# Loads, row products and stores in another order, one routed head ahead of the dots, and two levels of differences on GpSimd

## The chip, the cores and the metric

The kernel runs on one core of one Trainium2 chip. The core has five engines that run their own programs: TensorE (PE: matrix products), VectorE (DVE), ScalarE (ACT), GpSimd (POOL; it also issues the gathers) and SyncE (SP; its queue issues all other loads and stores, in the order of its program). They meet at semaphores. The metric is the device time of one execution in microseconds.

## The reference

Two layers of a trunk with 640 tokens of width 1024: 512 of a sample and 128 of a prompt, as blocks 0 to 3 and block 4 of 128 tokens each. Cut to what matters:

```python
for layer in range(2):
    mods = silu(c) @ ada_w + ada_b                 # six rows of 1024 for each group
    h = x * (1 + mods[1]) + mods[0]                # "modulate"
    proj = h @ w_in
    # three two-way scans over the tokens: gated delta, retention, HGRN
    o = [delta(proj, state), retention(proj, state), hgrn(proj, state)]
    x = layernorm(ALPHA * x + mods[2] * (merge(o) @ w_out)) * g1 + b1
    h2 = x * (1 + mods[4]) + mods[3]
    # experts: 8 heads, each routes a token to 16 of 16384 rows: 128 rows of each table
    idx, gate = top16(top16(q1 @ k1) + top16(q2 @ k2))
    f = sum_j gelu(h2 . peer_u[idx_j]) * gate_j * peer_v[idx_j]
    x = layernorm(ALPHA * x + mods[5] * f) * g2 + b2
```

All of it is in float32. The last x is the output; the states after the prompt's scans are outputs too.

## The kernel before, in words

Each engine's program is written out by hand, and the order of its instructions is the order of the code that writes them; semaphores that count the steps of a stage (`Marks`) hold an engine until another one has done a named step. SyncE's program, the code that begins with `first_slabs`, sets the order of all loads and stores.

A layer runs in stages over the five blocks. The first one (`mods1`) makes four chunks of 512 columns of the modulation rows in layer 0 (`row_chunk`, line 780, from slabs of 2 MB of `ada_w`), adds a bias (`row_sum`, L1676), stores them to `mod_scratch`, reads them back over all partitions (L473), modulates (L1680, L1682) and transposes to features (L791). Further row chunks are made in the scans' turns ("late chunks"), `IN_TURN` says how many in each. Then come the delta scan, retention and the HGRN scan (`hg`). A turn of `hg` takes one block through seven levels: for each, differences of cumulated gates (`differences`, L1993), an exponential on ScalarE (L1515), a product with q on VectorE (L2012) and with k on GpSimd (L2322), and on TensorE the products of the level (L1103), from which `scores` copies a masked part (L2000).

The branches are merged, projected (L1166) and added to x for blocks 3 and 4 (group A), and queries for the experts are made (L1194, L1179). Then the experts take the blocks in the order 3, 4, 0, 1, 2, so e = 0 is block 3. For each, GpSimd gathers 128 rows of `peer_u` (L2367) and VectorE takes 128 dots (L2213, `dots`); then 128 rows of `peer_v`, 96 added on TensorE (L1223) and 32 on VectorE (L2241, `sums`). Gathered rows go into a ring: 8 rows for e = 0 and 1, 21 after. `dots` can run steps of something else behind each dot: in e = 0 it is the routing of block 3's heads (28 steps a head, `route_step`, L2076 to L2147) and the merge of group B (blocks 0 to 2), in e = 1 the end of block 3 (`finish`) and group B's residual (`residual`, L1716 to L1729: mix, layernorm, `hm`, `h`), later `finish` of the block before. The step `h` of `residual` waits for the store of x of its block (`xb_stored`).

Of the kernel before, what the change touches and what calls it, by code (L numbers as in the profile page):

```python
# [20 lines left out]
P = 128  # L21
# [129 lines left out]
def trunk_program(nc, A, plan, debug=None):  # L151
    ctx = ExitStack()
    with ctx:
# [89 lines left out]
        xb_stored = sem("xb_stored")  # L243
# [8 lines left out]
        params_loaded = sem("params_loaded")  # L252
        states_loaded = sem("states_loaded")
# [18 lines left out]
        def csem(name):  # L272
# [23 lines left out]
            layer_done, ctx_zeroed, dot_done, axpy_done, diag_ready, rows_added, routed, scored, params_loaded, states_loaded, x_loaded,  # L296
            states_stored, early_bias_loaded, row_product, row_summed, rows_stored, mods_1_loaded, mods_a_loaded, mods_b_loaded, mods_e_loaded, xa_loaded, xa_stored, xb_loaded,
            xb_stored, xe_loaded, xe_stored, ln_a_loaded, ln_b_loaded, ln_e_loaded]
# [11 lines left out]
        def slabs_of_layer(l):  # L310
# [4 lines left out]
            for i in range(EARLY if l == 0 else 0):  # L315
                declare(("row", i), "ada", CHUNKS[l][i][1] * 512, f"s{i % 2}", layer=CHUNKS[l][i][0])
# [112 lines left out]
        def _(sp):  # L429
# [20 lines left out]
            sp.dma_start(x_dram[0:NS], A["x_sample"].rearrange("a (b p) d -> (a b) p d", p=P)).then_inc(copied, 16)  # L450
            sp.dma_start(x_dram[NS:NB], A["x_prompt"].rearrange("a (b p) d -> (a b) p d", p=P)).then_inc(copied, 16)
# [24 lines left out]
            def load_expert_block(l, e):  # L476
# [3 lines left out]
                load_mod(l, MODE, 5, 0 if b < NS else 1, mods_e_loaded)  # L480

            def store_expert_block(e):
# [5 lines left out]
                sp.dma_start(x_dram[b], XE).then_inc(xe_stored, 16)  # L488
                sp.dma_start(y, XE).then_inc(xe_stored, 16)

            def store_resid_block(b):

                sp.wait_ge(resid["B"].dve.sem, resid["B"].dve.value(("xb", b)))
                sp.dma_start(x_dram[b], XR["B"][:, b, :]).then_inc(xb_stored, 16)

            for l in range(DEPTH):
                names = slab_names[l]
                setup.join(sp)
                first = names.index(("dn", 0))

                def load_mods_1():
                    for q in (0, 1):
                        for g in range(GROUPS):
                            load_mod(l, MOD[:, q, g, :], q, g, mods_1_loaded)
                sp.dma_start(rows[0:60, :], A["dn_conv_w"][bass.ds(l, 1)].rearrange("a k (b p) -> (a k b) p", p=P)).then_inc(params_loaded, 16)
# [4 lines left out]
                sp.dma_start(wba[:, :, :], slab_src("in", l)[:, :, C_BA:C_BA + 16], allow_slow_non_contiguous=True).then_inc(params_loaded, 16)  # L510
                if l == 0:
                    sp.wait_ge(copied, 32)
                sp.dma_start(X, x_dram.rearrange("b p d -> p b d")).then_inc(x_loaded, 16)
                if l > 0:
                    load_mods_1()
                    load_slab(l, names[0])
                    load_slab(l, names[1])
# [5 lines left out]
                if l == 0:  # L523
                    for name in names[2:first + 2]:
                        load_slab(l, name)
                    sp.wait_ge(row_summed, EARLY)
                    sp.dma_start(mod_dram[0, :, 0:EARLY * 512], EARLY_ROWS).then_inc(rows_stored, 16)
                    sp.wait_ge(rows_stored, 16)
                    load_mods_1()
# [20 lines left out]
                hgo.join(sp)  # L550
                sp.dma_start(XR["A"], x_dram[3:5].rearrange("b p d -> p b d")).then_inc(xa_loaded, 16)
# [28 lines left out]
                store_expert_block(0)  # L580
# [5 lines left out]
                for e in range(1, NB):  # L586
                    sp.wait_ge(xe_stored, 32 * e)
                    if e == 2:
                        sp.wait_ge(xb_stored, 48)
                    load_expert_block(l, e)  # L590
                    store_expert_block(e)
# [1817 lines left out]
```

## Time and profile before

| what | value |
|---|---|
| time, median of 3 runs | 6471.75 us (6470.97 to 6485.54) |
| the profiled execution | 6502.23 us, its span 6500.40 |
| granted TensorE clock, mean | 0.868 of full speed |
| busy: TensorE, VectorE, GpSimd, ScalarE | 73%, 62%, 47%, 19% of the span |
| bytes moved | 1628.23 MB, mean 250 GB/s |

The busy shares are means over stages with different limits: TensorE is busy nearly throughout the products ahead of the scans and in the merge, VectorE and GpSimd in the experts, where the transfers run near 400 GB/s in many of the page's 40 slices. What an edit is worth has to be read in its own stage.

### The profile page before, as it was taken

To read this page: it belongs to the slowest core of one execution; us is meant where nothing else is said; L and a number is where in the kernel's file an instruction comes from. 1 tells how busy PE (TensorE), PEld (TensorE's weight loads), DVE (VectorE), ACT (ScalarE), POOL (GpSimd) and SP (SyncE) were. 2 spreads that over 40 slices of the span, in tenths; PEclk is the share of its full clock that TensorE was granted. 3 is DMA by queue.
4 is the path that set the end of the run, shared out by engine and by line. 5 is a ranking of instruction groups with operands and counts; after the bars stand their busy time and mean duration, and the time that the engine had idled before them with its cause. 6 is when DMAs were issued, how large, how long until landed. Compare 5 with 4: busy or idle time off the path is not lost. (4 is left out here: it accounts for less than half of the span.)

```text
span 6500.4 us, 53698 instructions
## 1 busy us (share of the span) xinstructions
PE 4738.0 (73%) x18289; PEld 2806.8 (43%) x18289; DVE 4029.9 (62%) x8153; ACT 1250.4 (19%) x2552; POOL 3075.3 (47%) x2828
## 2 busy tenths in 40 slices
PE   6999898998765718090979999889979564553628
PEld 3795644764323303040448946557534221221203
DVE  2561446159778696969235613661886887879682
ACT  1531142110211102020234312421011111110101
POOL 0000013027767777777700000220577677777775
PEclk8999999999887859595989999999989787776859
DMA  4001122469999999999920011125799899999997
GB/s 162 27 1 39 39 70 99 172 224 337 393 343 369 376 408 385 406 397 390 411 107 27 1 52 37 68 85 191 297 363 378 314 374 387 405 377 401 375 413 320
DMA packets 507384, 1628.23 MB, mean 250 GB/s; under 512 B 48336, under 2 KB 60774, under 8 KB 506934
## 3 DMA queue, kind: packets, MB, share of 16 engines
q0 software_dynamic: 368640, 1342.34, 53.4%
q1 hardware_dynamic: 138474, 282.46, 12.2%
q8 instruction: 149, 2.44, 0.2%
q14 instruction: 121, 0.99, 0.0%
HBM read 1605.65 MB, written 21.59 MB: 250 GB/s over the span
## 5 line engine op out<-in xcount | busy, mean ns | idle before, releaser
L1223 PE MATMUL ps<-slab,arena 128*128 128x512 f32 x896 | 402.7, 605 | 626.0 <-ACT arena L1589 623.2
L1223 PE MATMUL ps<-states,arena 128*128 128x512 f32 x1104 | 505.0, 606 | 216.5 <-ACT arena L1589 203.9
L1589 ACT ACTIVATE arena<-consts,arena 128x128 f32<-128x128 f32 x960 | 378.1, 401 | 1219.4 <-PE ps L1223 1215.1
L772 PE MATMUL ps<-hT,slab 128*128 128x512 f32 (+1 forms) x2048 | 566.0, 438 | 6.1 <-DVE arena L1751 6.1
L2367 POOL DMA_INDIRECT arena<-in_peer_u,peer_idxs x400 | 482.0, 1205 | 181.2 <-issue 98.2
L1223 PE MATMUL ps<-arena 128*128 128x512 f32 x1200 | 535.2, 594 | 13.5 <-DMA arena<-in_peer_v,peer_idxs 11.3
L1223 PEld LDWEIGHTS ps<-slab,arena 128*128 128x128 f32 x896 | 172.8, 194 | 849.6 <-issue 845.9
L2213 DVE CUSTOM_DVE_ANT_0 arena<-arena 128x1024 f32<-128x1024 f32 x400 | 494.9, 1245 | 35.7 <-DMA arena<-in_peer_u,peer_idxs 32.9
L1223 PE MATMUL ps<-hT,arena 128*128 128x512 f32 x544 | 245.4, 603 | 353.7 <-ACT arena L1589 353.0
L2322 POOL TENSOR_TENSOR slab<-slab,arena 128x256 f32<-128x256 f32 x140 | 163.8, 1194 | 689.3 <-ACT slab L1515 689.3
L2367 POOL DMA_INDIRECT states<-in_peer_u,peer_idxs x300 | 356.4, 1188 | 265.9 <-PE ps L1179 149.0
L2367 POOL DMA_INDIRECT arena<-in_peer_v,peer_idxs x400 | 415.4, 1038 | 124.7 <-issue 101.7
L1143 PE MATMUL ps<-hT,slab 128*128 128x256 f32 (+1 forms) x1536 | 436.3, 438 | 3.0 <-DVE arena L1751 3.0
L1223 PEld LDWEIGHTS ps<-states,arena 128*128 128x128 f32 x1104 | 211.2, 194 | 497.1 <-issue 484.7
L772 PEld LDWEIGHTS ps<-hT,slab 128*128 128x128 f32 x2048 | 313.9, 193 | 256.9 <-issue 256.9
L2294 POOL TENSOR_TENSOR arena<-arena,consts 128x512 f32<-128x512 f32 x20 | 25.8, 1310 | 831.1 <-DVE arena L1833 831.1
L2213 DVE CUSTOM_DVE_ANT_0 states<-states,arena 128x1024 f32<-128x1024 f32 x300 | 370.1, 1237 | 56.7 <-DMA states<-in_peer_u,peer_idxs 50.7
L2213 DVE CUSTOM_DVE_ANT_0 slab<-slab,arena 128x1024 f32<-128x1024 f32 x296 | 361.8, 1224 | 31.6 <-DMA slab<-in_peer_u,peer_idxs 20.6
L2367 POOL DMA_INDIRECT states<-in_peer_v,peer_idxs x300 | 312.5, 1042 | 113.2 <-issue 71.7
L1223 PEld LDWEIGHTS ps<-arena 128*128 128x128 f32 x1200 | 224.8, 190 | 310.7 <-issue 296.1
L2367 POOL DMA_INDIRECT slab<-in_peer_u,peer_idxs x296 | 312.8, 1057 | 90.2 <-issue 89.6
L1143 PEld LDWEIGHTS ps<-hT,slab 128*128 128x128 f32 x1536 | 296.9, 193 | 127.3 <-issue 6.1
(317 smaller groups left out, 8973.1 us busy)
## 6 DMA issues: line engine op xcount, KB each, us to landing
slab<-in_w_in SPq DMA_DIRECT2D x50, 2048.0 KB, 7.8
slab<-in_ada_w SPq DMA_DIRECT2D x24, 2048.0 KB, 8.3
arena<-in_w_branch SPq DMA_DIRECT2D x24, 1024.0 KB, 10.4
arena<-mod_scratch SPq DMA_DIRECT2D x36, 512.0 KB, 9.0
slab<-in_w_out SPq DMA_DIRECT2D x8, 2048.0 KB, 12.1
slab<-in_peer_wq SPq DMA_DIRECT2D x6, 2048.0 KB, 20.9
x_scratch<-arena SPq DMA_DIRECT2D x16, 512.0 KB, 5.7
arena<-in_peer_u,peer_idxs POOLq DMA_INDIRECT x400, 6.6
```

The costliest lines, as they stand in the source:

```text
L772: last = mm(bank(i0 + c, part), wt[:, k, c * P:(c + 1) * P], hT[:, k, t0:t0 + tn], start=(k == 0), stop=(k == KC - 1))
L1143: last = mm(ps[i % 2][:, 0:tn], slab_at(l, ("merge", g, m, hf))[:, k, c * P:(c + 1) * P], hT[:, k, t0:t0 + tn], start=(k == 0), stop=(k == ...
L1223: last = mm(ps[4 + half][:, :], diag[i % DIAGS], row(e, 1, j)[:, 512 * half:512 * half + 512], start=(i == 0), stop=(j == PE_SLOTS[-1]))
L1589: fn(diag[i % DIAGS], C["ident"], ACT.Copy, scale=PK["coef"][:, j:j + 1]).then_inc(diag_ready, 1)
L2213: v.tensor_tensor_reduce(out=row(e, 0, j), in0=row(e, 0, j), in1=h_block(e), scale=1.0, scalar=0.0, op0=ALU.mult, op1=ALU.add, accum_out=P ...
L2294: dn.pool.mark(g_.tensor_tensor(U["GRm"], U["GRm"], bc_mid(C[f"neg{d}"], H), ALU.add), ("GRm", d, n))
L2322: hg.pool.mark(g_.tensor_tensor(x, x, halves4(HG["k"][:, H * d:H * d + H, block_cols(n, d)], lv, d), ALU.mult), ("XK", lv, d, n))
L2367: g_.indirect_dma_start(out=row(e, table, j), out_offset=None, in_=rows_of, in_offset=bass.IndirectOffsetOnAxis(ap=PKU["idxs"][:, e * SLOT ...
```

## The change

It does five things. (1) Layer 0 loads the third row slab into another buffer at the start and x straight from the inputs; the rows are stored as soon as they are made, ahead of the slabs for the delta scan, and read back; x is copied to `x_scratch` later. In both layers the small transposes of parameters (`rowsT`) go behind the feature transposes, and in layer 1 x and the modulation rows load first. (2) An expert block is stored once, to `x_scratch` in layer 0 and to the output in layer 1; the modulation row for it loads for e below 3 only. (3) In `hg` the differences of levels 5 and 6 go from VectorE to GpSimd (`pool_differences`, ahead of its products of levels 3 and 4), late chunks move from levels 1 and 3 to 2 and 4, and the state update from level 5 to 6. (4) In group B's residual, `h` of a block comes after the layernorm of the next block (`finish_h`), with a semaphore of its own for each store. (5) One head instead of two is routed ahead of the dots; the first seven dots of e = 0 take four steps beside them instead of two, in e = 1 steps begin behind the seventh dot, and later behind the fifth.

```diff
@@ slabs and the first loads
-                declare(("row", i), "ada", CHUNKS[l][i][1] * 512, f"s{i % 2}", layer=CHUNKS[l][i][0])
+                declare(("row", i), "ada", CHUNKS[l][i][1] * 512, ("s0", "s1", "a", "s0")[i], layer=CHUNKS[l][i][0])
...
                 load_slab(0, ("row", 1))
+                load_slab(0, ("row", 2))
...
-            sp.dma_start(x_dram[0:NS], A["x_sample"].rearrange("a (b p) d -> (a b) p d", p=P)).then_inc(copied, 16)
-            sp.dma_start(x_dram[NS:NB], A["x_prompt"].rearrange("a (b p) d -> (a b) p d", p=P)).then_inc(copied, 16)
+            sp.dma_start(X[:, 0:NS, :], A["x_sample"].rearrange("a (b p) d -> p (a b) d", p=P)).then_inc(x_loaded, 16)
...
-                sp.dma_start(x_dram[b], XE).then_inc(xe_stored, 16)
-                sp.dma_start(y, XE).then_inc(xe_stored, 16)
+                sp.dma_start(x_dram[b] if l < DEPTH - 1 else y, XE).then_inc(xe_stored, 16)
...
+                if l == 0:
+                    load_slab(0, ("row", 3))
+                else:
+                    sp.dma_start(X, x_dram.rearrange("b p d -> p b d")).then_inc(x_loaded, 16)
...
@@ TensorE, mods1
-                pe.wait_ge(params_loaded, 96)
-                mods1.pe.mark(nc.tensor.transpose(ps[3][:, 0:63], rows[0:63, :], C["ident"][0:63, 0:63]), "rowsT")
                 if l == 0:
                     for i in range(EARLY):
                         row_chunk(l, i, ps[4 + i])
                 for b in range(NB):
                     to_features(mods1, b, b - 1 if b else None, HTOK[:, b, :])
+                pe.wait_ge(params_loaded, 80)
+                mods1.pe.mark(nc.tensor.transpose(ps[3][:, 0:63], rows[0:63, :], C["ident"][0:63, 0:63]), "rowsT")
@@ hg
-                        if lv in (1, 3):
-                            late_chunk(n, 1 if lv == 1 else 2)
+                        if lv in (2, 4):
+                            late_chunk(n, lv // 2)
...
-                        if lv == 5:
+                        if lv == 6:
                             pe.wait_ge(row_summed, chunk_no(l, n, IN_TURN[l][n]))
...
+                def pool_differences(n, lv):
+                    s = 1 << lv
+                    for d in DIRS:
+                        G = nodes(HG["G"][:, H * d:H * d + H, block_cols(n, d)], lv)
+                        ref = s - 1 if d == 0 else s
+                        w(hg.pe, ("A", lv - 4, d, n))
+                        hg.pool.mark(g_.tensor_tensor(nodes(HGU[d]["XX"][:, lv % 4], lv), G,
+                                                      G[:, :, :, ref:ref + 1].broadcast_to([P, H, P // (2 * s), 2 * s]), ALU.subtract), ("D", lv, d, n))
+
                 def hg_turn(n):
                     for lv in range(LEVELS):
+                        if lv + 2 in POOL_LEVELS:
+                            pool_differences(n, lv + 2)
@@ residual
                     yield from layernorm(st, xb, b, LNG[g])
+                    if i and g == "B":
+                        finish_h(i - 1)
+                        yield
...
-                    if g == "B":
-                        dve.wait_ge(xb_stored, 16 * (i + 1))
-                    st.dve.mark(tt(h, hm, mods[:, 1, :], ALU.add), ("h", b))
+                    if g == "A":
+                        finish_h(i)
+                        yield
+                if g == "B":
+                    for _ in range(4):
+                        yield
+                    finish_h(len(BLOCKS[g]) - 1)
                     yield
@@ experts
-                for _ in routing(0, 0, 2):
+                for _ in routing(0, 0, 1):
...
-                dots(0, routing(0, 2, R_HEADS), lambda j: 2, (100, 122, 124, 126))
+                dots(0, routing(0, 1, R_HEADS), lambda j: 4 if j < 7 else 2, (100, 122, 124, 126))
...
-                dots(1, finish_and_residual(), lambda j: 1, (0, 30, 32, 34))
+                dots(1, finish_and_residual(), lambda j: 1 if j >= 6 else 0, (0, 30, 32, 34))
...
-                    dots(e, finish(e - 1), lambda j: 1, (0, 30, 32, 34))
+                    dots(e, finish(e - 1), lambda j: 1 if j >= 4 else 0, (0, 30, 32, 34))
```

At the start of the program SyncE's loads stood like this before (`slab` and `arena` are buffers on the chip; `in_w_in` is the slab for the delta scan, and wba a small piece of the same weights):

```order
L434 DMA slab<-in_ada_w 128x8x512 x2
L440 DMA arena<-in_ada_b 2x2048
L449 DMA arena<-in_masks 128x1792
L450 DMA x_scratch<-in_x_sample 32x16384
L451 DMA x_scratch<-in_x_prompt 16x8192
...
L510 DMA wba<-in_w_in 128x8x16
L513 DMA arena<-x_scratch 128x5x1024
...
L434 DMA slab<-in_ada_w 128x8x512 x2
L434 DMA slab<-in_w_in 128x8x512 x2
L527 DMA mod_scratch<-arena 2x2048
L473 DMA arena<-mod_scratch 128x1024 x4
```

And now:

```order
L435 DMA slab<-in_ada_w 128x8x512 x2
L435 DMA arena<-in_ada_w 128x8x512
L442 DMA arena<-in_ada_b 2x2048
L451 DMA arena<-in_masks 128x1792
L452 DMA arena<-in_x_sample 128x4x1024
L453 DMA arena<-in_x_prompt 128x1024
L435 DMA slab<-in_ada_w 128x8x512
...
L519 DMA wba<-in_w_in 128x8x16
L522 DMA mod_scratch<-arena 2x2048
L476 DMA arena<-mod_scratch 128x1024 x4
L435 DMA slab<-in_w_in 128x8x512 x2
```

The third row slab stands ahead of the masks, and the rows' store ahead of the two slabs for the delta scan.

VectorE's program where routing meets the first dot of e = 0 (a dot is the L2213 pair, L2242 after the change), before:

```order
L2147 CAST peer_idxs<-arena 128x16
L2150 ISA
L2213 ISA states,arena<-states,arena 128x1024
L2213 ISA arena 128x1
L2076 MAX arena<-arena 128x8
L2213 ISA states,arena<-states,arena 128x1024
```

And now, where the cast is that of the first head and not of the second:

```order
L2176 CAST peer_idxs<-arena 128x16
L2179 ISA
L2242 ISA states,arena<-states,arena 128x1024
L2242 ISA arena 128x1
L2105 MAX arena<-arena 128x8
L2108 MAX_INDEX peer_ti<-arena 128x8
L2109 MATCH_REPLACE arena<-arena 128x128
L2112 MAX arena<-arena 128x8
L2242 ISA states,arena<-states,arena 128x1024
```

Four routing steps now stand between the first two dots.

## Rows read from the trace of the kernel before

**Rows 1.** Timeline, layer 0's start: start us, us, engine, line, operation; idle before.
```profile
20.18 1.09 DVE L1644 CAST level_mask<-arena 128x1792 uint8<-128x1792 f32 x1 [20.18 <-DMA arena<-in_masks]
22.93 0.06 DVE L1664 MEMSET small<- 128x1 f32 x1
29.15 0.34 PE L819 MATMUL ps<-consts,rows 63*128 63x63 f32 x1 [21.38 <-DMA wba<-in_w_in]
29.42 15.61 PE L780 MATMUL ps<-slab,small 128*2 128x512 f32 x32
46.87 13.90 PE L780 MATMUL ps<-slab,small 128*2 128x512 f32 x32 [1.84 <-DMA slab<-in_ada_w]
61.58 0.26 SPq L527 DMA_DIRECT2D mod_scratch<-arena  x1
77.82 1.23 DVE L1680 TENSOR_TENSOR arena<-arena 128x1024 f32<-128x1024 f32 x1 [16.27 <-DMA arena<-mod_scratch]
```
**Rows 2.** Waits of SyncE's queue: us in total, times, longest us.
```profile
SPq L456 <- DMA mod_scratch<-mod_row: 48.4, 16, 4.7
SPq L473 <- DMA mod_scratch<-arena: 6.8, 1, 6.8
SPq L596 <- DMA out_y_sample<-arena: 5.9, 2, 3.0
```
**Rows 3.** Timeline, SyncE's queue at layer 1's start.
```profile
3288.52 0.36 SPq L505 DMA_DIRECT2D rows<-in_dn_conv_w  x1
3291.06 0.58 SPq L513 DMA_DIRECT2D arena<-x_scratch  x1
```
**Rows 4.** HGRN turn without chunks, layer 1 (timeline); GpSimd's L2294 from groups: total, mean ns.
```profile
4316.80 2.35 DVE L1993 TENSOR_TENSOR slab<-arena 128x512 f32<-128x512 f32 x2
4327.16 1.28 DVE L1993 TENSOR_TENSOR slab<-arena 128x512 f32<-128x512 f32 x2
4316.44 2.16 POOL L2322 TENSOR_TENSOR slab<-slab,arena 128x256 f32<-128x256 f32 x2 [3.17 <-ACT slab L1515]
4329.99 5.89 PE L1103 MATMUL ps<-slab 128*128 128x128 f32 x48
L2294 POOL TENSOR_TENSOR arena<-arena,consts 128x512 f32<-128x512 f32 x20 | 25.8, 1310 | 831.1 <-DVE arena L1833 831.1
```
**Rows 5.** Windows, e = 0 (PE, PEld, DVE, ACT, POOL busy; PEclk, DMA, GB/s); L2367 alone.
```profile
4604.90:4763.20 158.30, 140.56 (x418) 80.23 (x416) 154.74 (x404) 9.33 (x19) 109.47 (x91) 0.97 0.96 355
4763.20:4834.30 71.10, 50.50 (x39) 0.86 0.95 348
```
**Rows 6.** Windows, dots of e = 2 in layer 1.
```profile
5427.00:5605.00 178.00, 7.51 (x22) 4.66 (x20) 167.13 (x276) 6.25 (x12) 138.07 (x132) 0.53 1.01 394
```
**Rows 7.** Windows, the first loads.
```profile
8.00:12.00 4.00, 0.00 (x0) 0.00 (x0) 0.00 (x0) 2.61 (x3) 0.00 (x0) 1.00 1.05 397
```
**Rows 8.** Timeline, first gather and first dot of e = 0, layer 1.
```profile
4576.30 0.29 DVE L2076 MAX8 arena<-arena 128x8 f32<-128x128 f32 x1 [0.18 <-DVE peer_idxs L2147]
4586.63 0.18 DVE L2147 CAST peer_idxs<-arena 128x16 uint32<-128x16 f32 x1
4596.44 1.22 DVE L2213 CUSTOM_DVE_ANT_0 states<-states,arena 128x1024 f32<-128x1024 f32 x1 [9.64 <-DMA states<-in_peer_u,peer_idxs]
4588.98 0.97 POOL L2367 DMA_INDIRECT states<-in_peer_u,peer_idxs  x1 [74.40 <-PE ps L1179]
```
**Rows 9.** Group B's residual, layer 1: timeline; then DMA issues of 5085 to 5140.
```profile
5071.34 1.22 DVE L1729 TENSOR_TENSOR arena<-arena 128x1024 f32<-128x1024 f32 x1 [2.42 <-DMA x_scratch<-arena]
5097.31 1.23 DVE L1729 TENSOR_TENSOR arena<-arena 128x1024 f32<-128x1024 f32 x1 [2.08 <-DMA x_scratch<-arena]
5129.54 1.22 DVE L1729 TENSOR_TENSOR arena<-arena 128x1024 f32<-128x1024 f32 x1 [8.61 <-DMA x_scratch<-arena]
5074.38 15.68 PE L1166 MATMUL ps<-slab,arena 128*128 128x512 f32 x32
slab<-in_peer_wq SPq DMA_DIRECT2D x2, 2048.0 KB, 27.5
```

More of the change, by code:

```diff
@@ L242, in trunk_program @@
         xb_loaded = sem("xb_loaded")
-        xb_stored = sem("xb_stored")
+        xb_stored = [sem(f"xb_stored{b}") for b in BLOCKS["B"]]
         xe_loaded = sem("xe_loaded")
@@ L523, in _ @@
                 if l == 0:
[L524 to L529, printed above, removed]
+                    sp.dma_start(x_dram[0:NS], A["x_sample"].rearrange("a (b p) d -> (a b) p d", p=P)).then_inc(copied, 16)
+                    sp.dma_start(x_dram[NS:NB], A["x_prompt"].rearrange("a (b p) d -> (a b) p d", p=P)).then_inc(copied, 16)
                 late = chunk_no(l, 0, 0)
@@ L586, in _ @@
                 for e in range(1, NB):
[L587 removed]
+                    sp.wait_ge(xe_stored, 16 * e)
                     if e == 2:
[L589 removed]
+                        for stored_block in xb_stored:
+                            sp.wait_ge(stored_block, 16)
                     load_expert_block(l, e)
[L591 to L592 removed]
+                    store_expert_block(l, e)
+                sp.wait_ge(xe_stored, 16 * NB)
                 sp.wait_ge(states_stored, 96)
@@ L1326, in _ @@
                 setup.join(act)
+                for b in range(NB):
+                    evac_hT(mods1, b)
                 w(mods1.pe, "rowsT")
                 mods1.act.mark(fn(rowsT, ps[3][:, 0:63], ACT.Copy), "rowsT")
-                act.wait_ge(params_loaded, 96)
+                act.wait_ge(params_loaded, 80)
                 mods1.act.mark(fn(aexp, vec24[:, 0:8], ACT.Exp), "aexp")
                 mods1.act.mark(fn(rt_lg, vec24[:, 16:24], ACT.Exp), "lgexp")
-                for b in range(NB):
-                    evac_hT(mods1, b)
                 mods1.join(act)
@@ L1771, in _ @@
                 setup.join(dve)
-                w(mods1.act, "rowsT")
+                if l == 0:
+                    for i in range(EARLY):
+                        row_sum(l, i, ps[4 + i])
+                dve.wait_ge(x_loaded, 32 if l == 0 else 16)
+                dve.wait_ge(mods_1_loaded, 64)
+                for b in range(NB):
+                    modulate(mods1, b)
                 mods1.dve.mark(v.tensor_copy(lb_cur, lb_all[:, bass.ds(l, 1), :].rearrange("p a h -> p (a h)")), "lb")
@@ L1775, in _ @@
                 mods1.dve.mark(ts(lb_one, lb_cur, -1.0, 1.0, ALU.mult, ALU.add), "lb1m")
-                if l == 0:
-                    for i in range(EARLY):
-                        row_sum(l, i, ps[4 + i])
-                dve.wait_ge(x_loaded, 16)
-                dve.wait_ge(mods_1_loaded, 64)
-                for b in range(NB):
-                    modulate(mods1, b)
                 mods1.join(dve)
@@ L2005, in hg_levels @@
                     for lv in range(LEVELS):
-                        if lv + 2 < LEVELS:
+                        if lv + 2 not in POOL_LEVELS and lv + 2 < LEVELS:
                             differences(n, lv + 2)
@@ L2023, in hg_levels @@
                                 hg.dve.mark(tt(U["qg"], U["eG"], HG["q"][:, :, block_cols(n, d)], ALU.mult), ("qg", d, n))
-                        if lv % 2 == 1 and lv // 2 < IN_TURN[l][n]:
-                            row_sum(l, chunk_no(l, n, lv // 2), ps[(3, 7, 3)[lv // 2]])
+                        for i, after in enumerate((1, 4, 6)):
+                            if lv == after and i < IN_TURN[l][n]:
+                                row_sum(l, chunk_no(l, n, i), ps[(3, 7, 3)[i]])
                     scores(n, LEVELS - 1)
```

52 lines of the change are left out of this document (35 added, 17 removed).

## The prediction

> **What bounds the kernel now.** I read the busy shares and the 40 slices first: TensorE is the busiest engine and still idles for a quarter of the span, so no engine is the bound throughout, and each stage has to be read by itself. Next came windows by stage, the timeline at each place that the change touches, and the waits of SyncE's queue.
>
> *Start of a layer.* Before layer 0 the clock runs on one thing at a time. The masks are in at 20.18 us and setup ends at 22.99. TensorE, though, waits 21.38 us in all until wba, the last of the small loads, is in at 29.15; then it makes four row products, the third after a wait of 1.84 for its slab. The rows are stored from 61.58, read back, and the first modulation starts at 77.82 [rows 1]. SyncE stands 6.8 us on that store, while its sixteen later stores of one row each wait 48.4/16 = 3.0 us [rows 2]. In layer 1 X is asked for at 3291.06, behind six small loads, the first at 3288.52 [rows 3].
>
> *HGRN scan.* Here VectorE and TensorE alternate. In the last turn of layer 1, which holds no row products, VectorE has no idle time in the middle of a turn, but TensorE from 4329.99 on does three levels in one run of 5.89 us [rows 4].
>
> *Experts.* In block 0's dot phase VectorE is the bound at first: 154.74 us busy of 158.30, 80 dots, 1.98 us per dot with two routing steps beside it; in the tail behind it 39 gathers take 71.10 us, or 1.82 each [rows 5]. In the dot phases of the last three blocks the transfers are the bound: DMA share 1.01 at 394 GB/s, with GpSimd busy 138.07 of 178.00 [rows 6].
>
> **The change part by part.** The sum is against the profiled execution (6502.23 us, 30.5 above the median of the three timed runs, 0.47%); the terms are small differences, so they are put on the median unscaled.
>
> *A. Layer 0's start.* Row 2's slab (2.1 MB) now loads ahead of the masks. At the 397 GB/s of this stretch [rows 7] it pushes them by 5.3 us, to 25.5; with the 22.99 - 20.18 = 2.8 us that setup takes behind the masks TensorE's products start near 28.3 instead of 29.42. Four chunks without the wait of 1.84 then end about 3.1 us earlier than before. The row store no longer has the 4 MB of the two delta slabs ahead of it on the queues: its wait goes from 6.8 to the 3.0 of other row stores, -3.8. The read-back to the first modulation (77.82 - 61.58 - 0.26 - 6.8 = 9.2 us) I leave as it is. The small transpose that has been moved behind the feature transposes costs 0.34 plus its copy, +0.6. Sum -6.3; -9 if the read-back is faster too, -3 if the store stays slow.
>
> *B. Layer 1's start.* The load of X and the mod rows are issued ahead of the six small loads: X at 3288.5 instead of 3291.06, so -2.6, and +0.6 for the transpose, -2 (-4 to 0).
>
> *C. One store per expert block instead of two.* At a layer's end SyncE waits 3.0 us for the last one [rows 2]. A store less gives its issue of some 0.4 us and part of the landing: -1 per layer, -2 (-4 to 0). The other stores and the last two blocks' mod loads are hidden by the dot phases.
>
> *D. The HGRN scan.* The differences of levels 5 and 6 leave VectorE: two pairs of 1.28 us per turn, ten turns, at most 25.6 us. On GpSimd no such operation is in the trace; the nearest is another two-operand one on 128x512 at 1.31 us each [rows 4], against 0.64 on VectorE, so four make 5.2 us per turn on an engine with long idle times. Where no row product lies in the turn, TensorE's run of three levels is what ends it, and the differences' place on GpSimd (each needs level n-4's product) comes no earlier than before: gain 0. In turns with three chunks, VectorE has those 2.56 us in its chain and the chunks lie elsewhere; I take -1 each for the four such turns (two in layer 0, two in layer 1), the two-chunk turns at 0: -4. The ends are -25.6 (all of it on the path) and +27 (the rival below).
>
> At this place a rule of the Trainium skill bears on the change. Two VectorE differences took 2.35 us at 4316.80 instead of 1.28, while GpSimd ran two products of its own from 4316.44 for 2.16 [rows 4]. The page "SBUF — State Buffer", section "Who interferes with whom", says that VectorE and GpSimd share one pair of ports as an exclusive lock, held for a whole instruction. The row is in line with it; by the rule every GpSimd difference would stop VectorE, and the term would be +27 instead of -4.
>
> *E. Routing.* The second head ahead of the dots takes VectorE from 4576.30 to 4586.81, 10.5 us. But the first gather starts at 4588.98 and was released by TensorE's query products, after 74.40 us of waiting, not by routing; the first dot waits 9.64 us more for its row to land [rows 8]. So this head was hidden, and the change puts its 28 steps beside the first seven dots. A dot itself is 1.22 us, so a step is (1.98 - 1.22)/2 = 0.38 and a dot with four steps 2.74. The dots now: 7 x 2.74 = 19.2, then the same 84 dots with two steps, and in the tail 7 gathers fewer, 32 x 1.82 = 58.3 instead of 71.1. That is 19.2 + 58.3 - 71.1 = +6.4 per layer, **+13**. Bounds: 0 where the tail swallows it, +21 where none of the 10.5 is hidden. No reason excludes a gain if the first gather comes earlier, but TensorE's release is unchanged.
>
> *F. Residual of blocks 0 to 2.* Now `h` of a block waits until x has been stored, 2.42, 2.08 and 8.61 us: 13.1 us of VectorE standing still with the dots queued behind it [rows 9]. The third is longest because the store is queued behind the two query slabs (4 MB, 27.5 us to landing). Deferring `h` lets dots run instead. But TensorE makes the features of block 0 before the products of block 2, and these features need `h(0)`. That moves from 5071.34 to where the next layernorm is done, about 5090; the products of block 2 take 15.68 us, so their first half is there at about 5101 and VectorE wants it at 5094: a new wait of 7, and 4 more on the second half, less than either because a dot or two lies between. With 1 us left of the third, some 10.6 of 13.1 come back elsewhere: -2.5 per layer (the same three waits stand in layer 0), **-5**. If the products come in time it is -27; if the ring of eight rows also runs dry, +8.
>
> *G. Experts 2 to 4.* `finish` starts four dots later. There the transfers are the bound [rows 6], and rows are freed a little earlier; -1 (-16 to 0).
>
> Sum: -6.3 - 2 - 2 - 4 + 13 - 5 - 1 = -7.3, or 6471.75 - 7.3 = **6464 us**.
>
> **Rivals.** *The residual's stalls go for good* and routing is swallowed by the tail. For it: ten or so dots could run in the place of the waits, and the dots' tail is paced by gathers, not by VectorE [rows 5]. Against it: the product of block 2 follows the features of block 0 on TensorE. F -27 instead of -5 and E at 0 instead of +13 give 6464 - 35 = 6429; F alone gives 6442. *GpSimd locks VectorE out* (the other sign): ten turns, four differences of 1.3 us each, 52 us of standing still less the 25.6 that VectorE no longer does, +27 in place of -4, so 6464 + 31 = 6495. It decides from the point where more than half of GpSimd's time falls on VectorE's work. For it stands the 2.35 us; against it, VectorE waits for TensorE in turns with chunks, where a lock costs nothing. *Routing wholly exposed*: E +21, 6472, no change. *The starts don't move*: A and B at 0, 6473, no change.
>
> **How the numbers follow.** My forecast and its two neighbours that don't leave the 0.3% (19.4 us, about what this measurement can tell from no change) hold 0.54; the first rival 0.32, counted as faster; the lock 0.14, slower. The likeliest case by itself lies between 6450 and 6476 (A to C at their ends, E from 0 to +21). The range reaches to the first rival with both parts, and short of the full lock: 6430 to 6490.
>
> **What would show it.** After the change: the first modulation near 71.5 us instead of 77.82; a store wait of about 3 us; the two GpSimd differences at about 1.3 us each and VectorE's own operations of the same stretch not longer (longer: the lock); the first dot of block 0 still some 7.5 us after the first gather, and seven dots of 2.7 us behind it; in the residual no wait for the stores, but one of TensorE's products of block 2 of about 7 us. I am wrong if that last wait is missing, if the first gather of block 0 starts before 4588.98 by more than the starts have moved, or if the dots of blocks 3 and 4 are bound by something that `finish` frees.

## The result: slower by half a per cent

The changed kernel takes 6508.41 us (median of 9 runs, 6491.44 to 6525.49), the one before 6475.96 beside it (9 runs, 6462.18 to 6489.85): a ratio of 1.0049, 95% interval 1.0035 to 1.0063. That is some 32 us slower, where 7 us less were forecast. The profiled execution took 6525.49 us (span 6523.7, clock 0.865). Both profiles are of executions slower than their kernel's median (by 17 us here, by 26 before), so a length read from one profile is one draw.

The start of layer 0 went as forecast, and a little better. Timeline of the changed kernel, which answers to [rows 1], then the wait of SyncE's queue that answers to [rows 2]:

```profile
25.19 1.09 DVE L1654 CAST level_mask<-arena 128x1792 uint8<-128x1792 f32 x1 [25.19 <-DMA arena<-in_masks]
28.28 16.12 PE L789 MATMUL ps<-slab,small 128*2 128x512 f32 x32 [20.53 <-DVE small L1674]
58.95 0.26 SPq L522 DMA_DIRECT2D mod_scratch<-arena  x1
69.84 1.23 DVE L1690 TENSOR_TENSOR arena<-arena 128x1024 f32<-128x1024 f32 x1 [10.93 <-DMA arena<-mod_scratch]
```
```profile
SPq L476 <- DMA mod_scratch<-arena: 1.4, 1, 1.4
```

Masks at 25.19 (25.5 forecast), products from 28.28 (28.3), the store's wait 1.4 instead of 6.8 (3.0 forecast), the first modulation 8.0 us earlier than in [rows 1].

Block 3's dots (e = 0) start with a gather that waits for TensorE as before [rows 8]. First the timeline of the changed kernel (first gather, first dot, eighth dot), then windows over the 128 gathers of `peer_u` of e = 0 in layer 1 (GpSimd busy, its gathers, TensorE clock, DMA share, GB/s), of the changed kernel and the one before:

```profile
4598.20 0.97 POOL L2407 DMA_INDIRECT states<-in_peer_u,peer_idxs  x1 [75.29 <-PE ps L1189]
4605.77 1.23 DVE L2242 CUSTOM_DVE_ANT_0 states<-states,arena 128x1024 f32<-128x1024 f32 x1 [20.43 <-DMA states<-in_peer_u,peer_idxs]
4624.50 1.23 DVE L2242 CUSTOM_DVE_ANT_0 arena<-arena 128x1024 f32<-128x1024 f32 x1 [0.22 <-DVE peer_idxs L2176]
```
```profile
4598.20:4847.77 249.57, 163.88 (x128) 0.93 0.94 344
```
```profile
4588.98:4830.07 241.09, 160.99 (x128) 0.95 0.96 356
```

VectorE now idles for 20.43 us ahead of the first dot, and the phase is 8.5 us longer (10.0 in layer 0). In the residual [rows 9] no wait for a store is left; in its place are the two on TensorE's products of block 2:

```profile
5120.83 0.69 DVE L1737 TENSOR_TENSOR arena<-ps,arena 128x512 f32<-128x512 f32 x1 [6.93 <-PE ps L1176]
5127.69 0.69 DVE L1737 TENSOR_TENSOR arena<-ps,arena 128x512 f32<-128x512 f32 x1 [3.29 <-PE ps L1176]
5112.29 15.37 PE L1176 MATMUL ps<-slab,arena 128*128 128x512 f32 x32
```

Where the time went shows in the dot phases of the last blocks, which the forecast had put at -1. Windows over the gathers of `peer_u`, columns as above: the changed kernel's e = 2, 3 and 4 of layer 1, then e = 3 and 4 of the kernel before.

```profile
5424.15:5600.87 176.72, 138.02 (x128) 0.53 1.00 391
5770.69:5960.59 189.90, 151.20 (x128) 0.54 0.97 359
6133.40:6319.28 185.88, 147.18 (x128) 0.52 0.97 366
```
```profile
5769.13:5945.02 175.89, 137.18 (x128) 0.54 1.00 393
6119.05:6293.21 174.16, 135.47 (x128) 0.53 1.01 395
```

e = 3 and 4 are 14.0 and 11.7 us longer (7.2 and 6.0 in layer 0), 39 us in all, e = 2 only 2.3 each. DMA's share of busy time stays near 1, but it moves 359 GB/s instead of 393. What lies behind it shows in single instructions (GpSimd, then VectorE without the short read of the sum behind each dot). First in step, the kernel before in its e = 3:

```profile
5877.65 0.99 POOL L2367 DMA_INDIRECT mod_row<-in_peer_u,peer_idxs  x1 [0.30 <-issue]
5878.95 0.97 POOL L2367 DMA_INDIRECT arena<-in_peer_u,peer_idxs  x1 [0.30 <-issue]
...
5877.88 1.23 DVE L2213 CUSTOM_DVE_ANT_0 hT<-hT,arena 128x1024 f32<-128x1024 f32 x1
5879.15 1.23 DVE L2213 CUSTOM_DVE_ANT_0 hT<-hT,arena 128x1024 f32<-128x1024 f32 x1
```

Then the changed kernel's e = 3:

```profile
5877.66 0.95 POOL L2407 DMA_INDIRECT hT<-in_peer_u,peer_idxs  x1 [0.30 <-issue]
5878.92 1.33 POOL L2407 DMA_INDIRECT hT<-in_peer_u,peer_idxs  x1 [0.30 <-issue]
5880.56 1.62 POOL L2407 DMA_INDIRECT states<-in_peer_u,peer_idxs  x1 [0.30 <-issue]
5882.49 0.98 POOL L2407 DMA_INDIRECT states<-in_peer_u,peer_idxs  x1 [0.30 <-issue]
...
5876.58 1.23 DVE L2242 CUSTOM_DVE_ANT_0 slab<-slab,arena 128x1024 f32<-128x1024 f32 x1
5878.22 1.22 DVE L2242 CUSTOM_DVE_ANT_0 slab<-slab,arena 128x1024 f32<-128x1024 f32 x1 [0.40 <-DMA slab<-in_peer_u,peer_idxs]
5880.15 1.23 DVE L2242 CUSTOM_DVE_ANT_0 hT<-hT,arena 128x1024 f32<-128x1024 f32 x1 [0.70 <-DMA hT<-in_peer_u,peer_idxs]
5881.44 1.22 DVE L2242 CUSTOM_DVE_ANT_0 hT<-hT,arena 128x1024 f32<-128x1024 f32 x1
```

In step, a dot starts about 0.2 us behind a gather's start and is all but done when the next gather starts; a gather then takes 0.95 to 0.99 (the two before, and the first and the last of the four). In the changed kernel a row comes 0.40 late, the dot is still in its middle when the next gather starts, and this one ends 5880.25 - 5879.44 = 0.81 us behind the dot's end, at 1.33 instead of 0.97; the same follows at 1.62.

This holds throughout. In the phases of e = 2 to 4 of all nineteen profiles of this document 2930 gathers take over 1.1 us, and each of them ends 0.78 to 0.84 us behind the end of the VectorE operation (mostly a dot) that ran when it started. They are 13 to 22 of the 128 in every phase under 178 us and 29 to 63 in every one over 180. GpSimd waits for nothing else: 0.30 us stand ahead of each gather, so a phase lasts 127 such pauses (38.7 us) and the gathers' own time, 137.2 + 38.7 = 175.9 us in the kernel before (e = 3, layer 1) and 151.2 + 38.7 = 189.9 in the changed one. What a held gather loses is lost for good, for none takes under 0.93. Rows also land sooner where the phase is slow. DMA views over e = 4 of the kernel before and e = 3 of the changed one (packets; then issues and their median us to landing):

```profile
DMA packets 18874, 68.74 MB, mean 395 GB/s; under 512 B 2097, under 2 KB 2097, under 8 KB 18871
...
slab<-in_peer_u,peer_idxs POOLq DMA_INDIRECT x48, 7.7
```
```profile
DMA packets 18725, 68.19 MB, mean 359 GB/s; under 512 B 2083, under 2 KB 2083, under 8 KB 18722
...
slab<-in_peer_u,peer_idxs POOLq DMA_INDIRECT x50, 6.3
```

6.3 us to landing and not 7.7: here the rows are not slower, fewer of them are under way at a time. Over all profiles, though, a phase's median is 6.1 to 6.6 us in those over 180 us and 6.5 to 10.2 in those under 178, half of the latter (38 of 78) at 6.5 or 6.6: a long time to landing was seen in short phases alone, a short one in both kinds.

### The profile page after: what moved, and what is told of

Its sections match the earlier page's. It is cut to its first block and busy times, and to the rows that moved or that the text cites. A ratio compares the mean times of both kernels' runs of the same rounds, so it can differ in the third digit from the quotient of the medians.

```text
span 6523.7 us, 53699 instructions
## 1 busy us (share of the span) xinstructions
PE 4733.8 (73%) x18289; PEld 2816.4 (43%) x18289; DVE 4030.0 (62%) x8113; ACT 1250.0 (19%) x2552; POOL 3140.8 (48%) x2868
## 5 line engine op out<-in xcount | busy, mean ns | idle before, releaser
L2242 DVE CUSTOM_DVE_ANT_0 arena<-arena 128x1024 f32<-128x1024 f32 x400 | 491.7, 1236 | 31.5 <-DMA arena<-in_peer_u,peer_idxs 27.6
L2362 POOL TENSOR_TENSOR slab<-slab,arena 128x256 f32<-128x256 f32 x140 | 140.4, 1029 | 585.3 <-ACT slab L1525 585.2
L2242 DVE CUSTOM_DVE_ANT_0 states<-states,arena 128x1024 f32<-128x1024 f32 x300 | 368.9, 1232 | 81.0 <-DMA states<-in_peer_u,peer_idxs 76.0
L2242 DVE CUSTOM_DVE_ANT_0 slab<-slab,arena 128x1024 f32<-128x1024 f32 x296 | 360.5, 1224 | 43.9 <-DMA slab<-in_peer_u,peer_idxs 34.2
L2407 POOL DMA_INDIRECT slab<-in_peer_u,peer_idxs x296 | 333.7, 1127 | 90.2 <-issue 89.9
```

Of the source, the lines that this page charges most:

```text
L2242: v.tensor_tensor_reduce(out=row(e, 0, j), in0=row(e, 0, j), in1=h_block(e), scale=1.0, scalar=0.0, op0=ALU.mult, op1=ALU.add, accum_out=P ...
L2362: hg.pool.mark(g_.tensor_tensor(x, x, halves4(HG["k"][:, H * d:H * d + H, block_cols(n, d)], lv, d), ALU.mult), ("XK", lv, d, n))
L2407: g_.indirect_dma_start(out=row(e, table, j), out_offset=None, in_=rows_of, in_offset=bass.IndirectOffsetOnAxis(ap=PKU["idxs"][:, e * SLOT ...
```

## The experiments

Three things differ in e = 3 and 4: `finish` is later, a store is gone, and the modulation row isn't loaded. The first four runs undo one at a time, and the single head of e = 0. Code cuts here leave out the waits and semaphore counts that go with them; ratios are to the kernel before, with their 95% intervals.

**The row for every e.**
```diff
-                if e < 3:
-                    load_mod(l, MODE, 5, 0 if b < NS else 1, mods_e_loaded)
+                load_mod(l, MODE, 5, 0 if b < NS else 1, mods_e_loaded)
```


> The changed kernel, but the modulation row for the expert blocks loads again for e = 3 and 4 too (one load of 512 KB more per block, and the wait for it). In the profile of the changed kernel the gathers of peer_u for e = 3 and 4 take 181 to 189 us a phase instead of 174 to 175, those of e = 2, where the row still loads, 176. Theory 'too little backlog' (fewer bytes beside the gathers leave the queue with fewer rows under way, the dots then fall on the next gather's start): the four phases of e = 3 and 4 go back to about 176 us and the kernel gains 25 to 35 us on the changed one, a ratio to before near 1.000 instead of 1.005. Rival 'late finish' (steps of finish from the fifth dot on are what does it): nothing changes, ratio near 1.005, phases of e = 3 and 4 still 181 us or more.

Measured: 1.0005 (0.9992 to 1.0019). Windows of e = 3 and 4, layer 1:
```profile
5734.74:5908.41 173.67, 134.96 (x128) 0.54 0.99 390
6080.92:6254.07 173.15, 134.44 (x128) 0.53 1.01 395
```
The ratio falls by 0.0044, some 28 us (16 to 41), with 512 KB more to move per block. Leaving out this load alone carries most of the loss.

**`finish` from the first dot.** `lambda j: 1 if j >= 4 else 0` became `lambda j: 1` for e from 2 on.

> The changed kernel, but finish of the block before takes its steps from the first dot on in e = 2, 3 and 4, as before the change. Theory 'too little backlog': phases of e = 3 and 4 stay at 181 us or more, ratio near 1.005. Rival 'late finish': the six phases of e = 2 to 4 go back to 174 or 175 us, about 35 to 40 us are gained, ratio 0.999 to 1.000.

Measured: 1.0050 (1.0032 to 1.0067); two of the four phases at 180 us. The late finish is not the cause.

**Two stores again.**
```diff
-                sp.dma_start(x_dram[b] if l < DEPTH - 1 else y, XE).then_inc(xe_stored, 16)
+                sp.dma_start(x_dram[b], XE).then_inc(xe_stored, 16)
+                sp.dma_start(y, XE).then_inc(xe_stored, 16)
```


> The changed kernel, but every expert block is stored twice again (to x_scratch and to the output; 512 KB more beside the gathers of each block from e = 1 on). Theory 'too little backlog': one load's worth of bytes is back in each phase, so e = 3 and 4 look like e = 2 of the changed kernel, 176 us, and e = 2 goes to 174; 25 to 40 us gained, ratio 0.999 to 1.001. If only the load of the modulation row counts and not the bytes, or in the rival 'late finish': no change, ratio near 1.005.

Measured: 1.0029 (1.0012 to 1.0045), three of the four phases at 184 to 190 us. Bytes as such don't do it; the interval touches that of the changed kernel, so a small gain is neither shown nor excluded.

**Two heads ahead of the dots.**
```diff
-                for _ in routing(0, 0, 1):
+                for _ in routing(0, 0, 2):
-                dots(0, routing(0, 1, R_HEADS), lambda j: 4 if j < 7 else 2, (100, 122, 124, 126))
+                dots(0, routing(0, 2, R_HEADS), lambda j: 2, (100, 122, 124, 126))
```


> The changed kernel, but two heads are routed ahead of the dots again and the dots of e = 0 take two steps throughout. In the profile the gathers of peer_u of e = 0 take 251 and 250 us in the changed kernel and 241 in the one before. If routing costs what these phases show, they go back to 241 us and 17 to 19 us are gained: ratio 1.002. If the longer phase has another reason (merge steps, the clock), it stays at 250 and the ratio at 1.005.

Measured: gathers of e = 0 in 242.1 and 241.6 us, as expected; the ratio 1.0042 (1.0026 to 1.0059) misses the 1.002 that was expected: beside the chance of the later phases it is too blunt for 17 us.

Next: what does the load do? One idea was that it makes VectorE late once, so that rows lie ready.

**Work on VectorE, and one part alone.** A reduction of the row ahead of dots 24 to 26 in e = 3 and 4:
```diff
+                        if e > 2 and j in PAD_AT:
+                            ex[e].dve.mark(v.tensor_reduce(PK["dot"][:, j:j + 1], row(e, 0, j), AX.X, ALU.add), ("pad", j))
+                            w(ex[e].dve, ("pad", j))
```


> The changed kernel with work added: in e = 3 and 4, ahead of the dots 24, 25 and 26, VectorE also sums the row that it is about to take (a reduction over 128x1024, about 1.2 us each, its result overwritten). No byte is moved more. Theory 'no landed row in reserve' (in a good phase a dot starts 0.21 us behind a gather and a row lands before it is wanted; where rows land just in time each late row delays the dot, and the gather that can only get under way at a dot's end; the load of the modulation row helped because it delayed the dots once, behind the gathers): the pad makes the same reserve, the dots run 7.5 us or more behind their gathers instead of 6.2, the phases of e = 3 and 4 go from 181 to 189 us to 177 or less, and the kernel gains 15 to 30 us although it does 14 us more on VectorE: ratio 1.000 to 1.0025. Rival 'the load's bytes in the queues': no gain, phases of 181 us or more, ratio 1.005 or above.

Measured: 1.0071 (1.0046 to 1.0097), phases of e = 3 and 4 of 187 to 200 us. The idea falls in this form.

The kernel before with `if e < 3:` ahead of the load, and nothing else:

> The kernel before with one part of the change alone: the modulation row for the expert blocks loads for e below 3 only. If this load is the whole of the loss: phases of e = 3 and 4 of 180 us or more instead of 174 to 175, ratio 1.004 to 1.006. If it needs the single store or the late finish beside it: ratio 1.000 to 1.002.

Measured: 1.0023 (1.0003 to 1.0042); e = 3 stays at 175 us, e = 4 takes 194 and 188 in its one profile. So this part alone costs time, by the ratio about half of the loss (2 to 27 us).

**The load and two heads.** Both edits above in the changed kernel.

> The changed kernel with the modulation row loaded for every e and two heads routed ahead of the dots. What is left of the change: the starts (8 to 12 us), the residual, the scan's differences, one store. By the stages of the profiles: 8 to 12 from the starts, some 20 from the residual, less the finish from the fifth dot on: ratio 0.995 to 0.998. If the two heads are worth nothing over several executions, as the ratio of the run with two heads alone has it (1.0042 beside 1.0049): 1.000.

Measured: 0.9983 (0.9968 to 0.9998), with one phase of 189.65 us: the load makes the slow phase rare, not impossible. Against the row for every e alone (1.0005) the two heads are worth 14 us (1 to 27).

**The residual alone,** in the kernel before:
```diff
+                    if i and g == "B":
+                        finish_h(i - 1)
+                        yield
-                    if g == "B":
-                        dve.wait_ge(xb_stored, 16 * (i + 1))
-                    st.dve.mark(tt(h, hm, mods[:, 1, :], ALU.add), ("h", b))
```


> The kernel before with one part of the change alone: in the residual of blocks 0 to 2, h of a block comes after the layernorm of the next, each store with a semaphore of its own, and the steps beside the dots of e = 1 begin behind the seventh. The prediction priced it at -2.5 a layer, its rival at -13. In the profile of the changed kernel the gathers of peer_u of e = 1 take 4 and 11 us less. Stalls gone for good: the wait for the products of block 2 is under 2 us, ratio 0.996 to 0.997. The prediction's new wait: 7 us and 4 us on the products of block 2, ratio 0.999.

Measured: 0.9995 (0.9983 to 1.0007), -3 us (-11 to +5).

**A bare wait.** The second form of the idea: VectorE idles once for two rows, without work.
```diff
+                        if e >= 3 and j == 26:
+                            need_row(dve, l, e, 0, j + 2)
```


> The changed kernel with one wait added and nothing else: in e = 3 and 4 VectorE waits ahead of dot 26 also for row 28 to have landed, so that it stands idle once for about two rows while the gathers go on. No byte and no operation more. Theory 'no landed row in reserve, and a reserve comes only where VectorE idles' (the pad kept VectorE busy, and with it the gathers out; the load of the modulation row delays rows, so VectorE idles): the dots then run 7.5 us or more behind their gathers, phases of e = 3 and 4 take 177 us or less instead of 181 to 189, 20 to 30 us gained, ratio 1.000 to 1.0025. Rival 'it is the load itself' (its bytes in the queues or what it does to the transfers): no gain, 181 us or more, ratio about 1.005.

Measured: 1.0089 (1.0067 to 1.0111), worse; the profile's four phases take 178 to 192 us. VectorE, then GpSimd, behind that wait, in the shortest of them:
```profile
5825.22 1.22 DVE L2244 CUSTOM_DVE_ANT_0 hT<-hT,arena 128x1024 f32<-128x1024 f32 x1 [3.15 <-DMA hT<-in_peer_u,peer_idxs]
5826.37 1.22 DVE L2244 CUSTOM_DVE_ANT_0 hT<-hT,arena 128x1024 f32<-128x1024 f32 x1
5827.52 1.22 DVE L2244 CUSTOM_DVE_ANT_0 hT<-hT,arena 128x1024 f32<-128x1024 f32 x1
...
5824.42 0.93 POOL L2409 DMA_INDIRECT states<-in_peer_u,peer_idxs  x1 [0.30 <-issue]
5825.66 1.60 POOL L2409 DMA_INDIRECT mod_row<-in_peer_u,peer_idxs  x1 [0.31 <-issue]
5827.56 1.99 POOL L2409 DMA_INDIRECT arena<-in_peer_u,peer_idxs  x1 [0.30 <-issue]
```
With rows in reserve VectorE runs its dots without a gap, one each 1.15 us, and beside them a gather takes up to 1.99 us instead of 0.93: it starts 0.04 us into a dot and ends 0.81 behind its end. The reserve itself slows the gathers, and is eaten up.

**The wait beside the load, and in its place,** both with two heads and in e = 2 to 4:

> The changed kernel with the modulation row loaded for every e, two heads ahead of the dots (as the run that had 0.9983) and the wait for two rows in e = 2, 3 and 4. Theory of the reserve: no phase of e = 2 to 4 above 176 us, where that run still had one of 188; ratio 0.995 to 0.998. Rival: the wait is worth nothing beside the load, ratio 0.998 to 1.000.

> As the one before, but the modulation row loads for e below 3 only, as in the changed kernel. Theory of the reserve: the wait stands in for the load, same time, ratio 0.995 to 0.998. Rival 'it is the load itself': phases of e = 3 and 4 of 181 us or more, ratio 1.002 to 1.004.

Measured: 1.0128 (1.0102 to 1.0155), all six phases at 191 to 197 us; and 1.0094 (1.0072 to 1.0116), five of six at 188 to 201. Even with the load the wait brings the slow phase, in all six phases of this profile.

**Other bytes, late and early.** 512 KB that nobody uses, behind the load of x (late) or behind the first step of `finish` (early), in e = 3 and 4; the edit of the late one:
```diff
+                    if e >= 3:
+                        sp.dma_start(MODR["B", 0][:, e - 2, :], A["peer_u"][0, 0:P, :]).then_inc(spare_loaded, 16)
```


> The changed kernel, and in e = 3 and 4 a load of 512 KB that nobody uses (128 fixed rows of peer_u into a free buffer), issued right behind the load of x of the block, where the load of the modulation row stood. Nothing but SyncE at the layer's end waits for it. Theory 'bytes beside the gathers at that place' (they keep the transfers behind the gathers, rows land 7.5 us or more after issue, VectorE waits a little for each row and never runs two dots back to back, gathers start undisturbed): phases of e = 3 and 4 at 177 us or less, 20 to 30 us gained, ratio 1.000 to 1.0025. Rival 'it was the wait of finish for the row, or the row itself': phases of 181 us or more, ratio about 1.005.

> As the one before, but the 512 KB are issued early in the phase, behind the first step of finish, ahead of the store of the block. While finish runs the transfers have room (245 to 330 GB/s). Theory 'bytes at that place': they are gone when the room is, phases of e = 3 and 4 stay at 181 us or more, ratio 1.004 to 1.006. Rival 'any 512 KB more in the phase': like the late load, 1.000 to 1.0025.

Measured: late 1.0020 (1.0000 to 1.0040), early 1.0061 (1.0038 to 1.0084). Windows of e = 3 of the late one, in layers 0 and 1:
```profile
2559.01:2746.02 187.01, 148.30 (x128) 0.54 0.98 365
5776.69:5953.25 176.56, 137.86 (x128) 0.55 1.00 388
```
The place counts: by the ratios late bytes give back over half of the loss and early ones nothing, although in the early one's profile three of the four phases take 174.7 to 177.0 us and only one 190.6. Late bytes don't do it in each phase either.

**A second late load** beside the row for every e, with two heads, in e = 2 to 4:

> The changed kernel with the modulation row loaded for every e and two heads ahead of the dots (0.9983 in its run) and a second unused load of 512 KB at the same place in e = 2, 3 and 4. Theory 'bytes at that place': all six phases of e = 2 to 4 at 176 us or less, ratio 0.995 to 0.998. If one load was enough and the second only costs its own transfer of 1.3 us: 0.998 to 0.999.

Measured: 0.9981 (0.9967 to 0.9995), all six phases at 173 to 177 us; no faster than with one (0.9983).

**The scan.** In the changed kernel, differences back on VectorE (`POOL_LEVELS = ()`); then the second-load kernel with the whole part undone; then the same with the differences alone undone.

> The changed kernel, but the differences of levels 5 and 6 are on VectorE again; the late chunks and the state update stay where the change put them. In the profiles the HGRN scan (first product of k and q to the first merge product) takes 292 to 296 us in layer 0 and 258 in layer 1 with the differences on VectorE, 296 and 262 after the change. If the differences on GpSimd cost this: 292 to 293 and 258, ratio 0.0005 to 0.001 below the changed kernel's 1.005 (at the edge of what can be told). If the moved chunks and update cost it: 296 and 262 as in the changed kernel. If GpSimd's differences locked VectorE out as the rival had it, they would give back some 27 us.

> The kernel of the second late load (modulation row for every e, two heads, one more unused load in e = 2 to 4; 0.9981) with the whole part on the HGRN scan undone: differences on VectorE, chunks behind levels 1 and 3, update behind level 5. The scan then takes 292 to 296 and 258 us as in the kernel before, some 5 us less: ratio 0.996 to 0.9985.

> As the kernel of the run before with 0.9965, but of the part on the HGRN scan the moved chunks and update are kept and only the differences stay on VectorE, as in the run that took 282 and 252 us for the scan (293 and 258 in the kernel with 0.9965). If the two add up: scan 282 and 252 us, some 17 us less, ratio 0.993 to 0.995. If the short scan was the luck of one execution: 293 and 258, ratio 0.9965.

Measured: 1.0020 (1.0002 to 1.0037); 0.9965 (0.9947 to 0.9982); 0.9953 (0.9936 to 0.9970). The scan's length (first product of k and q to the first merge product), layers 0 and 1: before 296.3 and 258.5 us, changed 296.1 and 261.6, differences back 282.1 and 251.6, part undone 292.7 and 258.3, last kernel 282.6 and 251.6. First and last starts of these products in the run with the differences back (1175.6 - 893.6 for layer 0), then VectorE and GpSimd at one place of the fourth turn of layer 1, in the changed kernel and in that run:
```profile
L1100 PE MATMUL ps<-arena x160: 275/275/377, 893.6 to 4274.0; 128*128 128x128 f32 x160
L1153 PE MATMUL ps<-hT,slab x1536: 379/486/847, 1175.6 to 4776.3; 128*128 128x256 f32 x96, 128*128 128x384 f32 x96
```
```profile
4283.59 1.54 DVE L2051 TENSOR_TENSOR arena<-arena 128x512 f32<-128x512 f32 x1
4285.06 1.02 DVE L2048 COPY small<-arena 128x4 f32<-128x4 f32 x1
...
4283.16 2.88 POOL L2352 TENSOR_TENSOR slab<-arena 128x512 f32<-128x512 f32 x2 [4.91 <-PE ps L1113]
```
```profile
4243.22 0.68 DVE L2051 TENSOR_TENSOR arena<-arena 128x512 f32<-128x512 f32 x1
4243.82 0.16 DVE L2048 COPY small<-arena 128x4 f32<-128x4 f32 x1
```
Beside GpSimd's differences the same two operations take 1.54 and 1.02 us instead of 0.68 and 0.16. Over all of both scans (the same two lines in the changed kernel, then with the differences back; ns: shortest, median, longest of 20):
```profile
L2051 DVE TENSOR_TENSOR arena<-arena x20: 1201/1371/1547, 908.1 to 4331.5; 128x512 f32<-128x512 f32 x20
L2048 DVE COPY small<-arena x20: 152/688/1019, 905.9 to 4329.9; 128x4 f32<-128x4 f32 x20
```
```profile
L2051 DVE TENSOR_TENSOR arena<-arena x20: 674/680/1201, 907.1 to 4286.6; 128x512 f32<-128x512 f32 x20
L2048 DVE COPY small<-arena x20: 148/156/703, 905.3 to 4285.9; 128x4 f32<-128x4 f32 x20
```
The last kernel is 0.47% faster than the one before, but short of the 0.993 to 0.995 that was expected. Against the kernel with the whole part undone it gains 0.0012, some 8 us (from a gain of 24 to a loss of 8): the ratios alone don't show the gain of the moved chunks, while the scan lengths of 282 and 252 us came out as expected.

## Why the prediction was wrong

The step that failed is in C: "The other stores and the last two blocks' mod loads are hidden by the dot phases", costed at nothing. Leaving the loads out costs 28 us (1.0049 against 1.0005), most of the 32. I had looked for what a removed load frees, never for what its going could cost. G stood on a misreading too: it takes the transfers for the bound in these phases, but GpSimd issues its gathers there without ever waiting, in the kernel before as well. The 40 us in which [rows 6] show it idle are 0.30 us ahead of each of its 132 instructions there. So the length of a phase hangs on how many gathers start in the middle of a dot, and no term of the prediction held that.

*C and G.* Shown: the loss sits in e = 3 and 4, in gathers that a VectorE operation holds up (45 and 42 in layer 1's two phases, 19 and 16 before); it goes with the load; by the ratios late bytes of another kind give part of it back, early ones nothing, and neither work nor a wait on VectorE stands in for it. In the profiles of the seven kernels that load the row for every e, 1 of 28 phases of e = 3 and 4 is over 180 us (three of the seven have a second late load besides); in those of the seven without it and without late bytes, 13 of 28 (those with added work or waits on VectorE left out of both). Argued, not shown: that late bytes put rows under way when `finish` ends, so that VectorE waits a little for each row and its dots stay behind the gathers' starts. The landing times fit this only in part, as half of the good phases have 6.5 us like the slow ones. Open: why other bytes help less (1.0020) than the row (1.0005; the intervals overlap), and what starts a slow phase in one execution and not in the next.

*A, B and the stores at a layer's end.* Layer 0's first products behind the features start 8.5 us earlier (forecast -6.3), the same in layer 1 come 4.1 us sooner behind layer 0's last `peer_u` gather, and the stretch behind layer 1's last one is 2.8 us shorter (forecast -2 and -2 together). Right, somewhat too small.

*D* was forecast at -4 and came out at +3 in this pair of profiles (-0.2 and +3.1), with two large terms in it that I had not separated. The moved chunks and update give: 533.7 us for both scans with the differences on VectorE, against 551.0 with the whole part undone (554.8 before), -17 to -21. The differences on GpSimd take back 557.7 - 533.7 = 24. These lengths repeat: 556.8 to 557.8 in the thirteen profiles with the scan as changed, 533.7 and 534.2 with the differences back, 549.8 to 551.0 in three of the four with the scan as before (554.8 is the fourth). By the runs the differences give back 19 us (4 to 33; 1.0020 against 1.0049), which agrees. So the mechanism of the rival in which GpSimd locks VectorE out is there, at nearly its price (+27), only hidden behind a gain that I had put at a few us. Its terms were others, though: not 52 us of standing still less 25.6 saved. VectorE's other operations in the scans got some 25 us longer (20.7 of it on L2048 and L2051), and the scans grew by as much, as if the differences that left VectorE had saved nothing, which is how D had it. That VectorE's operations got longer was the sign of the lock that the prediction named. The rule of the Trainium skill weighed there ("SBUF — State Buffer", "Who interferes with whom": an exclusive lock held for a whole instruction) pointed at this cost; the 2.35 us of [rows 4] were its sign, and I took it as too weak.

*E* (its "block 0" is e = 0, block 3) was right in mechanism, mis-sized: +18.5 (10.0 and 8.5) against +13. TensorE still releases the first gather, so the head was hidden before. The first seven dots take 4624.50 - 4605.77 = 18.7 us (19.2 forecast); mis-sized was the shorter tail, which gives back 7.5 and 9.3 us and not 12.8.

*F* was right: waits of 6.93 and 3.29 us on the products of block 2 (7 and 4 forecast), -3 by the run alone (-11 to +5; -5 forecast). The rival in which the stalls go for good falls. In the pair of profiles the phase of e = 1 is 4 and 11 us shorter, but over all profiles it takes 209 to 238 us, so the run decides.

By parts: -8.5 - 4 - 3 (starts, ends) + 3 (scan) + 18.5 (routing) - 3 (residual) + 28 (load) = +31, measured +32. That they meet so closely is in part luck: the load's 28 us are uncertain by some 13 each way, the two profiles alone are only 23 us apart, and their parts are mixed here with ratios of runs.

## What to carry to other kernels

Where GpSimd issues transfers and VectorE eats them at nearly the same pace, taking out a load that seems only to use bandwidth can cost time: look at each engine's single instructions and what stands between them, not at busy shares (0.30 us ahead of each of 128 gathers looked like an engine with time to spare), and undo each part by itself even if it is priced at nothing. An edit with small net effect may be two large ones; the stage's length with one of them undone tells (here some -19 and +24). An operation moved from VectorE to GpSimd may be paid for on VectorE all the same (here 24 us for 40 of them).

## What was not expected of the hardware

A gather's issue on GpSimd takes 0.93 to 0.98 us beside a VectorE that waits now and then, and up to 1.99 when it starts just behind a dot's start. Counted over every gather of the nineteen profiles that started at least 0.1 us into a VectorE operation with over 0.35 us of it left: all 4625 that met a dot and all 389 that met a `tensor_tensor` took over 1.1 us; of the 546 that started anywhere in a reduction (`tensor_reduce`) none did, though most of these last only 0.4 us. The Trainium skill ("SBUF — State Buffer", "Who interferes with whom") infers that `tensor_tensor` doesn't hold up GpSimd's making of transfers; for these gathers the rows differ from it, and the rows decide.

A phase of 128 gathers of the same rows (e = 2 to 4) takes 172 to 178 us in most profiles and up to 194 in others (201 with added waits or work on VectorE), and one execution can have both kinds: a single profile says little of it, and ratios over several runs are needed.
